# A first projection taken in quarters of the model dimension instead of halves

**Profile.** How to read it: one execution, slowest core, us unless ns; L and a number is a source line. 1 busy time by engine, 2 the same in 40 slices (tenths; PEclk the granted TensorE clock), 3 DMA queues, 4 the chain that set the end, 5 groups by cost and what they waited for, 6 DMA issues and landing times.

```text
span 1328.7 us, 28221 instructions
## 1 busy us (share of the span) xinstructions
PE 1297.7 (98%) x12158; PEld 840.7 (63%) x12158; DVE 593.2 (45%) x955; ACT 357.5 (27%) x586; POOL 131.3 (10%) x136
## 2 busy tenths in 40 slices
PE   6999999999999999999999999999999999999996
PEld 4758799998858533456666654545666654556542
DVE  5435755555544514803813732561380381373413
ACT  3334644443434400100700610010160060061001
POOL 0120000000030000000401310000140140131000
PEclk9999999999999999999999999999999999999999
DMA  9999986654693999999999999999999999999991
GB/s 349 361 339 328 359 297 192 192 197 146 259 311 129 421 383 422 384 397 402 421 419 417 420 420 417 420 375 395 408 421 418 419 421 418 417 421 419 417 396 43
DMA packets 113618, 471.41 MB, mean 355 GB/s; under 512 B 10123, under 2 KB 48821, under 8 KB 77654
## 3 DMA queue, kind: packets, MB, share of 16 engines
q1 hardware_dynamic: 111152, 463.80, 88.5%
q10 hardware_dynamic: 1766, 3.70, 0.7%
q0 software_dynamic: 576, 2.10, 0.4%
HBM read 465.43 MB, written 4.13 MB: 353 GB/s over the span
## 4 chain that ended last, share of the span: by engine, by line
PE 92%; DVE 4%; DMA 2%; issue 1%; ACT 1%; POOL 0%; SPq 0%; DVEq 0%; POOLq 0%; ACTq 0%
PE ps L2330 40%; PE ps L2376 18%; PE ps L1917 4%; PE ps L1918 4%; PE ps L1919 4%; PE ps L2345 3%; PE ps L1867 2%; PE ps L1965 2%; DMA token_rows<-y_rows,rti 1%; PE ps L2138 1%; PE ps L2139 1%; PE ps L2140 1%; PE ps L1930 1%; PE ps L1931 1%; PE ps L1932 1%; PE ps L2253 1%
## 5 line engine op out<-in xcount | busy, mean ns | idle before, releaser
L2330 PE MATMUL ps<-ering,xg 128*32 128x512 f32 (+1 forms) x6144 | 585.0, 539 | 1.9 <-DVE sq L1711 1.9
L2330 PEld LDWEIGHTS ps<-ering,xg 128*32 128x32 f32 x6144 | 317.3, 109 | 263.3 <-issue 158.7
L2376 PE MATMUL ps<-ering,eT 128*32 128x512 f32 x1176 | 243.4, 593 | 0.0
L2376 PE MATMUL ps<-wsum,eT 128*32 128x512 f32 x392 | 182.8, 594 | 0.0
L1711 DVE TENSOR_TENSOR sq<-sg,ps 128x512 f32<-128x512 f32 (+1 forms) x48 | 29.7, 619 | 329.3 <-PE ps L2330 245.7
L1121 ACT ACTIVATE sg<-ps 128x512 f32<-128x512 f32 (+1 forms) x48 | 26.1, 544 | 539.0 <-PE ps L2330 539.0
L812 POOL TENSOR_TENSOR sq<-ering 128x512 f32<-128x512 f32 x70 | 96.4, 1377 | 725.3 <-DMA ering<-in_moe_w_down 584.0
L1185 DVE TENSOR_TENSOR low<-ring,high 128x1024 fp32r<-128x1024 f32 (+1 forms) x104 | 122.6, 1202 | 71.5 <-ACT high L851 71.3
L2376 PEld LDWEIGHTS ps<-ering,eT 128*32 128x32 f32 x1176 | 94.4, 110 | 49.1 <-issue 31.7
L1917 PE MATMUL ps<-hx,high 128*128 128x256 f32 x432 | 119.8, 277 | 2.3 <-DVE hx L1239 2.3
L1919 PE MATMUL ps<-hx,low 128*128 128x256 f32 x432 | 119.5, 277 | 0.0
(11 more groups left out here) (295 smaller groups left out, 1622.5 us busy)
## 6 DMA issues: line engine op xcount, KB each, us to landing
ering<-in_moe_w_down SPq DMA_DIRECT2D x112, 1024.0 KB, 13.0
ering<-in_moe_w_gate SPq DMA_DIRECT2D x64, 1024.0 KB, 11.2
ering<-in_moe_w_up SPq DMA_DIRECT2D x64, 1024.0 KB, 13.2
ering<-in_moe_w_gate SPq DMA_DIRECT2D x64, 768.0 KB, 10.2
ering<-in_moe_w_up SPq DMA_DIRECT2D x64, 768.0 KB, 11.6
ring<-in_w_ada SPq DMA_DIRECT2D x40, 1024.0 KB, 7.7
ring<-in_ffn_w_gate SPq DMA_DIRECT2D x11, 1024.0 KB, 6.6
ring<-in_ffn_w_up SPq DMA_DIRECT2D x11, 1024.0 KB, 9.6
```

The lines of the kernel that those rows point to most:

```text
L2330: last = mm(ps[32 * c:32 * c + 32, bank, 0:width].rearrange("p (n r) -> p n r", r=64), xg[:, kk, at, 32 * g:32 * g + 32], w[t][:, c, :, :] ...
L2376: last = mm(ps[32 * group:32 * group + 32, bank, :], h, w, start=(n, x) in DOWN_BEGINS, stop=(n, x) in DOWN_ENDS, skip_group_check=True)
```

**Timings so far.**

| what | value |
|---|---|
| time, median of 3 runs | 1332.6 us (1331.96 to 1333.09) |
| the profiled execution: own time, span | 1330.48 us, 1328.7 us |
| TensorE (PE) busy | 1297.7 us, 98% of the span |
| VectorE (DVE) busy | 593.2 us, 45% |
| ScalarE (ACT) busy | 357.5 us, 27% |
| chain that ended last, by engine | PE 92%, DVE 4%, DMA 2% |
| granted TensorE clock | 0.997 of full speed |
| moved by DMA | 471.41 MB, mean 355 GB/s |

**Reference program.**

```python
sh1, sc1, g1, sh2, sc2, g2 = split(silu(c) @ w_ada[l] + b_ada[l], 6)   # 1024 -> 6 * 1024, for c and c_ctx
h = rmsnorm(x, norm1_g[l]) * (1.0 + sc1) + sh1                         # x: (128, 1024) for each group
proj = h @ w_in[l]                                                     # 1024 -> 384 + 256 + 64 + 512
cq, ckv_raw, kpe, u = split(proj)
q = rmsnorm(cq) @ w_uq[l]; ckv = rmsnorm(ckv_raw)                      # then attention, pooling, experts
```

**Patch.** The projection of the first layer goes through four quarters of the input dimensions. Each quarter has its own modulation (two items, each of four slices of 256 shift and 256 scale columns) and two transfers of `w_in`. The squares of x are summed by ScalarE from x as it arrives; x is copied out of PSUM by VectorE and ScalarE; the cache is turned first. The items of the next quarter stand behind the blocks 4 and 7 of the first, 3 and 6 of the second, 2 and 5 of the third; the turn follows one block after the second of them. Two of the later modulation items are moved from behind the latents' squares to in front of the wait for them. A block of a quarter takes six matmuls.

```diff
-HALF_COLS = ((0, 512), (512, QL + KL + ROPE), (704, 1216))
-HK = KD // 2
-
-HALF_PIECE = (0, 0, 1, 1, 2, 3, 4, 4, 5, 5)
-HALF_OFFSET = (0, 128, 0, 128, 0, 0, 0, 128, 0, 128)
-HALF_PIECES = 6
-
-IN_LAST, IN_LATENTS = (5, 4), (4, 2)
-
-
-FIRST_ITEMS = KD // 2
+QUARTERS = 4
+QK = KD // QUARTERS
+QUARTER_COLS = ((0, 640), (640, 1216))
+
+
+QUARTER_PIECE = (0, 0, 0, 0, 1, 2, 3, 3, 3, 3)
+QUARTER_OFFSET = (0, 128, 256, 384, 0, 0, 0, 128, 256, 384)
+QUARTER_WIDTH = (512, 128, 128, 512)
+QUARTER_PIECES = 4
+
+IN_LAST, IN_LATENTS = (7, 4), (6, 2)
+
+
+FIRST_ITEMS = 2
...
-    out = begin[:FIRST_ITEMS] + [("cache", 0, 0)] + [("in", 0, j) for j in range(3)] + begin[FIRST_ITEMS:] + [("in", 0, j) for j in range(3, 6)]
+    out = [("cache", 0, 0)]
+    for quarter in range(QUARTERS):
+        out += begin[FIRST_ITEMS * quarter:FIRST_ITEMS * (quarter + 1)] + [("in", 0, 2 * quarter), ("in", 0, 2 * quarter + 1)]
...
-                    half, k = divmod(j, FIRST_ITEMS)
-                    to = ring[:, n % SLOTS, :].rearrange("p (k s n) -> p k s n", k=2, s=2)
+                    quarter, k = divmod(j, FIRST_ITEMS)
+                    to = ring[:, n % SLOTS, :].rearrange("p (k s n) -> p k s n", k=4, s=2)
                     for i in range(2):
-                        begin = D * i + 512 * half
-                        sp.dma_start(to[:, :, i, :], w["ada"][0][:, 2 * k:2 * k + 2, begin:begin + 512]).then_inc(s, 16)
+                        begin = D * i + 256 * quarter
+                        sp.dma_start(to[:, :, i, :], w["ada"][0][:, 4 * k:4 * k + 4, begin:begin + 256]).then_inc(s, 16)
                 elif kind == "in" and l == 0:
-                    a, b = HALF_COLS[j % 3]
-                    sp.dma_start(slot(n, HK, b - a), w["in"][0][:, j // 3 * HK:(j // 3 + 1) * HK, a:b]).then_inc(s, 16)
+                    a, b = QUARTER_COLS[j % 2]
+                    sp.dma_start(slot(n, QK, b - a), w["in"][0][:, j // 2 * QK:(j // 2 + 1) * QK, a:b]).then_inc(s, 16)
...
+            act.wait_ge(cleared, 2)
+            A(stat[:, 31:32], eps[:, 0:1], ACT.Sqrt)
+            act.wait_ge(x_router_in, 32)
+            for b in range(2):
+                A(sq[:, 4 * b:4 * b + 4, :].rearrange("p k t -> p (k t)"), xin[:, b, :], ACT.Square, accum_out=stat[:, b:b + 1]).then_inc(sq_ready, 2)
+            act.wait_ge(sq_ready, 4)
+            A(rt[:, :], stat[:, 0:2], ACT.Sqrt, scale=1.0 / D, bias=eps[:, 0:1]).then_inc(rt_ready, 1)
             act.wait_ge(vecT_ready, 1)
-            act.wait_ge(cleared, 1)
             A(silu_c[:, :, 0:2].rearrange("p k c -> p c k"), vecT[:, V_CC:V_CC + 2 * KD].rearrange("p (c k) -> p c k", c=2), ACT.Silu).then_inc(silu_ready, 1)
-
-            squared = [0]
+            act.wait_ge(xT_done, 1)
+            for q in range(2):
+                A(xT[:, 4 * q:4 * q + 4, T:2 * T], ps[:, 3 + q, :].rearrange("p (k t) -> p k t", k=4), ACT.Copy).then_inc(x_ready, 1)
+            act.wait_ge(direct_used, DIRECT_USED["cache", 0])
+            A(ckvT[:, :, 2 * T:], ps[:, 5, 0:2 * PAST].rearrange("p (k t) -> p k t", k=KK), ACT.Copy)
+            A(kpeT[:, 2 * T:], ps[:, 5, 2 * PAST:3 * PAST], ACT.Copy).then_inc(cacheT_ready, 1)
+
+            squared = [4]
...
+            def first_rows(quarter):
+
+                act.wait_ge(ada_used, FIRST_ITEMS * (quarter + 1))
+                if quarter >= 2:
+                    act.wait_ge(mod_first_turned, quarter - 1)
+                done, _ = of_quarter((rows_first_ready, mrow_ready), quarter)
+                A(mrow[:, (quarter + 1) % 2, :], ps[:, ROWS_BANK, :], ACT.Copy).then_inc(done, 1)
+
+            def norm_b_first(quarter):
+
+
+                act.wait_ge(normed, quarter // 2 + 1)
+                act.wait_ge(*of_quarter((amod_first_ready, amod_ready), quarter))
+                k = 2 * quarter + 1
+                for b in range(2):
+                    h = hT[:, k, b * T:(b + 1) * T]
+                    last = A(h, h, ACT.Identity, bias=mod[:, 0, k, b:b + 1], scale=amod[:, 0, 0, k, b:b + 1])
+                if quarter == QUARTERS - 1:
                     last.then_inc(h_last_ready, 1)
                     act.wait_ge(h_last_ready, 1)
                 else:
                     step(last)
-                A(hx[:, x, 0, :], hT[:, x, :], ACT.Copy).then_inc((hxh_first_ready, hxh_ready)[half], 1)
-
-            norm_a(0)
-            first_rows(0)
-            upto(first("in", 0, 0) + 1)
-            norm_b_first(0)
-            upto(first("in", 0, 0) + HALF_PIECES)
-            first_rows(1)
-            norm_b_first(1)
+                done, _ = of_quarter((hxh_first_ready, hxh_ready), quarter)
+                A(hx[:, k, 0, :], hT[:, k, :], ACT.Copy).then_inc(done, 1)
+
+            for quarter in range(QUARTERS):
+                q = first("in", 0, 2 * quarter)
+                first_rows(quarter)
+                upto(q + 1)
+                norm_b_first(quarter)
+                upto(q + QUARTER_PIECES)
...
+            def take_first(quarter):
+
+
+                dve.wait_ge(*of_quarter((mod_first_turned, modT_done), quarter))
+                x = slice(2 * quarter, 2 * quarter + 2)
+                summed = stat[:, 32:40].rearrange("p (q b) -> p q b", b=2)
+                step(V.reduce_sum(summed, mod_turned(0)[:, :, :, 0:2].rearrange("p q c b -> p q b c"), AX.X))
+                to = mod[:, 0, 0:16, :].rearrange("p (s r) b -> p s r b", s=2)[:, :, x, :]
+                bias = vecT[:, V_BADA:V_BADA + 16].rearrange("p (s r o) -> p s r o", s=2, o=1)[:, :, x, :].to_broadcast([128, 2, 2, 2])
+                done, n = of_quarter((mod_first_ready, mod_ready), quarter)
+                V.tensor_tensor(to, summed.rearrange("p (s r) b -> p s r b", s=2), bias, ALU.add).then_inc(done, 1)
+                dve.wait_ge(done, n)
+                g = vecT[:, V_N1 + 2 * quarter:V_N1 + 2 * quarter + 2].rearrange("p (m o) -> p m o", o=1).to_broadcast([128, 2, 2])
+                done, n = of_quarter((amod_first_ready, amod_ready), quarter)
+                V.scalar_tensor_tensor(amod[:, 0, 0, x, :], mod[:, 0, 8 + 2 * quarter:10 + 2 * quarter, :], 1.0, g, ALU.add, ALU.mult).then_inc(done, 1)
+                dve.wait_ge(done, n)
...
+                step(V.tensor_copy(hx[:, k, 0, :], hT[:, k, :]))
+                V.tensor_tensor(hx[:, k, 1, :], hT[:, k, :], hx[:, k, 0, :], ALU.subtract).then_inc(hx_begun, 1)
+
+            def lows_of_last(quarter):
+
+                k = 2 * quarter + 1
+                dve.wait_ge(*of_quarter((hxh_first_ready, hxh_ready), quarter))
+                V.tensor_tensor(hx[:, k, 1, :], hT[:, k, :], hx[:, k, 0, :], ALU.subtract).then_inc(hx_ready, 1)
...
-            add_squares(0, (1, 2, 3))
-            dve.wait_ge(rt_ready, 1)
-            V.reciprocal(rt[:, :], rt[:, :]).then_inc(rs_ready, 1)
             dve.wait_ge(rs_done, 1)
+            dve.wait_ge(x_ready, 4)
             first_normed(0)
-            take_first(0)
-            norm_b_first(0)
-            upto(first("in", 0, 0) + 1)
-            lows_of_last(0)
-            take_cache(0)
-            upto(first("in", 0, 0) + 2)
-            first_normed(1)
-            upto(first("in", 0, 0) + HALF_PIECES)
-            take_first(1)
-            norm_b_first(1)
-            lows_of_last(1)
+            for quarter in range(QUARTERS):
+                q = first("in", 0, 2 * quarter)
+                take_first(quarter)
+                norm_b_first(quarter)
+                if quarter:
+                    upto(q + 1)
+                lows_of_last(quarter)
+                upto(q + QUARTER_PIECES)
+                if quarter == 0:
+                    first_normed(1)
...
-            first_mod_rows(range(3))
...
+            turn_cache(0, 5)
+            pe.wait_ge(vecT_ready, 1)
             spread(0)
+            pe.wait_ge(silu_ready, 1)
+            first_mod_rows(range(2))
             turn_first(0)
 
...
-                    for half in range(2):
+                    for quarter in range(QUARTERS):
                         for i, (bank, side) in enumerate(blocks):
-                            if i == 3 and half == 0:
+                            if i == 8 and quarter == 0:
                                 pe.wait_ge(cacheT_ready, 1)
-                            project_half(half, i, bank, side)
-                            if half == 0:
-
-                                if 2 <= i < 2 + FIRST_ITEMS:
-                                    first_mod_rows(range(FIRST_ITEMS + i - 2, FIRST_ITEMS + i - 1))
-                                if i == 6:
-                                    turn_first(1)
+                            project_quarter(quarter, i, bank, side)
+                            if quarter < QUARTERS - 1 and i in (4 - quarter, 7 - quarter):
+
+                                x = FIRST_ITEMS * (quarter + 1) + (i == 7 - quarter)
+                                first_mod_rows(range(x, x + 1))
+                            if quarter < QUARTERS - 1 and i == 8 - quarter:
```

(112 more changed lines are left out.)

**Estimate beforehand.** TensorE was taken to bound the changed stretch: -7.1 (start) + 2.4 (items) + 1.2 (turns) + 4.2 (stalls) = +0.7 us, called no change that counts, 1333.2 us; range 1328.5 to 1337.0.

**After the run.** Change in run time: +0.34%.

The changed kernel takes 1336.5 us (1334.5 to 1339.7, eight runs) against 1331.9 us of the kernel before: a ratio of 1.0034 with a 95% interval of 1.0026 to 1.0043, so 4.5 us slower. The forecast was 1333.2 us.

What follows compares the result with a forecast made beforehand.

Steps and rivals of the forecast that it cites:

- slower by over 0.2%: Whole kernel: the outcome of a time more than 0.2% above the kernel before, given a chance of 0.26.
- the forecast of +0.7 us: Changed stretch: earlier start -7.1, two more items +2.4, turns +1.2, added stalls +4.2, summing to +0.7 us.
- TensorE bounds the stretch: Input projection to the latents' sums of squares, 25.63 to 59.89 us: TensorE hardly stops, so gains or losses reach the end.
- The gaps: TensorE stalls at the three quarter turns: 3.3 us each, partly covered by leftover blocks, 5.4 us against about 1.2 before.
- the pricing of these gaps by their length alone: Quarter boundaries: stalls entered the sum only as +4.2 us of waiting, with products kept at about 0.116 us each.
- the start gained: Input projection: first product at 18.5 us, 7.1 earlier, needing two modulation items instead of four and norm work on two slices.
- More work in the stretch: Projection: two more modulation items between products cost 2.4 us; three turns instead of one, about 0.6 each, cost 1.2.
- the two moved items only pay for the smaller cover: Behind the stretch's end: they fill the wait for the squares, whose cover shrank from 5.5 to 2.7 us.
- the low parts are split before the turn: Faster way to miss: with an earlier first modulation too, stalls are only about 2 us and the kernel ends at 1329.5.
- the 1 KB rows of the quarter loads arrive slowly: Slower way to miss, in the quarters' transfers: the kernel is then slower; no size of its own given.

**Why the forecast had the wrong size.**

The main cause of the measured loss of 4.5 us is TensorE waiting at the three boundaries between quarters, and the half clock behind two of these waits. At a boundary TensorE turns the rows of the next quarter's modulation, and then waits for VectorE, which takes the modulation, norms x and splits off the low part of the quarter's first weight piece. With that piece split ahead of the modulation, and nothing else altered, the kernel took 1330.2 us instead of 1336.5 (ratio to the kernel before 0.9989 instead of 1.0034). The traces account for it: the products of the queries, which end the stretch, came 6.65 us earlier. Of this, 3.20 are shorter waits (5.49 down to 2.29 us in all), about 3.24 the half speed that was gone, and 0.23 an earlier first product.

- The time lies inside the forecast's range of 1328.5 to 1337.0 us, 0.5 us under its end, and "slower by over 0.2%" had a chance of 0.26. That the range held it is in part luck: the forecast of +0.7 us had no term for what made up most of the loss.
- That TensorE bounds the stretch, so that its loss reaches the end, was right: in the profiled execution the queries' products stand 6.57 us later than before and the whole kernel took 9.2 us longer (1339.66 against 1330.48); the median shows 4.5.
- The gaps were sized right. The forecast said that 3.3 us from the turn's end to the next quarter's first product would be covered by one, two and three blocks of 0.7 us each, leaving 5.4 us (its own terms add up to 5.7); the trace shows 2.54, 1.83 and 1.12, together 5.49, and the kernel before had 1.20.
- The step that failed is the pricing of these gaps by their length alone. Behind the first two the granted clock fell to 0.50, which is 1.2 GHz of the two levels 1.2 and 2.4 GHz, and a product took 0.21 us instead of 0.12. With the gaps filled by matmuls that nobody reads, and every first product as late after its turn as before, the clock stayed at 1.00 and the time was 1332.3 us: by the ratios to the kernel before (1.0034 less 1.0007 of 1331.9 us) 3.6 us of the loss were clock, not wait. The Trainium skill, "TensorE: Matmul & The Clock Gate", Part 1, says that the gate knows only these two levels and goes by how busy the engine has lately been; the trace agrees with the levels, 0.50 and 1.00 in the stretches of two microseconds that hold no change.
- The first product came at 20.00 us, not 18.5, so the start gained 5.6 us instead of 7.1. The trace shows what the estimate left out: the second of the two modulation items that the first product needs had not landed. Its weight loads on TensorE (PEld) waited for the transfer until 13.87. With the gaps filled TensorE began its first item earlier (11.91 instead of 12.71), the second again waited for its transfer, and the first product came at 19.76. Both lines (timeline: start us, busy us, engine, line, operation, idle time and releaser in brackets), changed kernel first:

```profile
13.87 0.16 PEld L1910 LDWEIGHTS ps<-ring,silu_c 128*32 128x32 f32 x8 [0.95 <-DMA ring<-in_w_ada]
...
13.62 1.07 PE L1910 MATMUL ps<-ring,silu_c 128*32 128x512 f32 x8 [0.65 <-DMA ring<-in_w_ada]
```

- More work in the stretch was sized about right: an item between blocks costs 1.2 us (23.81 to 27.12 less eighteen products at 0.117), and the turns last 0.5 each, where 0.6 was forecast.
- That the two moved items only pay for the smaller cover in front of the sums of squares was right: put back, they left a wait of 1.49 us and the kernel took 1338.3 us.
- The forecast named two ways to miss. One was that the low parts are split before the turn, with stalls of only about 2 us and 1329.5 us; the changed kernel does not do that, and made to do nearly that it waited 2.29 us and took 1330.2. The other was that the 1 KB rows of the quarter loads arrive slowly. From the first product to 75 us no wait of TensorE is put down to a transfer, so this is no cause of the gaps. Ahead of it there is the wait shown above, and from 10 to 20 us the DMA moved 362 GB/s against 382 before; that the shorter rows are the reason was not tested.

By these terms the forecast of +0.7 us would have been about +2.2 with the later start, and +5.4 with the 3.24 us that half speed cost in the profiled execution, against the 6.57 measured there; the rest is open. With the gaps filled and the clock at 1.00 the queries' products stood 2.88 us later than before (70.69 against 67.81) while the whole kernel was slower by 0.9 us (-0.3 to 2.1). That this is so near the forecast's 0.7 is in part luck too, since the start alone was off by 1.5. In the two profiled executions the 2.88 us shrink to 1.57 at the end. Of this, 0.73 came back in the second layer's output projection (19.99 us before, 19.26 with the gaps filled), whose products stood 0.118 and 0.113 us apart at a granted clock of 1.00 in both; what sets this distance is not shown.

**What to carry to other kernels.**

Price a new wait of the busiest engine twice: its length, and the slowed work behind it if the granted clock falls. When a pipeline is cut into more, smaller rounds, the hand-over of each round comes round more often with less work to cover it, so take out of the hand-over whatever does not depend on it: here one split of a weight piece, 1.15 us in each chain, turned a loss of 4.5 us into a gain of 1.6 us (0.3 to 2.7). Of that gain the trace shows 0.08 us at the queries' products; where the rest comes from is not shown. Filling the wait with useless matmuls brought back the clock but not the wait.

**What the runs showed of the hardware.**

Two waits of TensorE of 2.54 and 1.83 us between long busy stretches were each followed by products at half speed, although the engine had resumed work; a third of 1.12 us was not. With the two moved items put back, which leaves the code up to there as it was, a wait of 2.53 us was followed by no fall, and one of 1.83 us was. So the length of the wait alone does not settle it; what does stays open. Across the executions of the changed kernel the time went from 1334.5 to 1339.7 us, with the mean granted clock at 0.996 in the fastest and 0.992 in the slowest.

In the slowest the second layer's projection, whose code is the same as before, also met a lowered clock: TensorE waited 2.65 us for VectorE, and behind it the granted clock was 0.88 from 345 to 355 us. Another 1.7 us went there (its sums of squares began 8.16 us later than before, against 6.49 at the end of the feed-forward stage). In the kernel before the clock fell at this place too, to 0.58 and 0.57 from 330 to 334 us, but ahead of the projection, while TensorE made modulation items and the chain of waits ran over VectorE. There it cost nothing: from the end of the feed-forward stage to the projection's first product the chain takes 14.62 us in the kernel before and 14.61 in the changed one, whose clock stayed at 1.00 there. Half speed costs time where the chain runs through the slowed work.
